# LayerNorm statistics: eight products on TensorE sum the squares, and GpSimd raises to the power -1/2

### Which function is being tuned?

```python
def conformer_conv(x, norm_g, pw1_w, pw1_b, dw_w, dw_b, ln_g, ln_b, pw2_w, pw2_b):
    a, b = jnp.split(rmsnorm(x, norm_g) @ pw1_w + pw1_b, 2, axis=-1)
    h = a * jax.nn.sigmoid(b)
    h = lax.conv_general_dilated(
...
    h = jax.nn.silu(layernorm(h, ln_g, ln_b))
    return h @ pw2_w + pw2_b
```

### What was edited?

VectorE no longer adds the squared tiles. TensorE multiplies each of the eight tiles by `mean_w` and accumulates in `bank[1]`: four products after the first half of the squares, four after the second. ScalarE copies the variance plus 1e-6 out of the bank (Identity instead of Sqrt). GpSimd raises the 256 columns to the power -0.5, with the exponent read from one column of `nhalf`; VectorE's reciprocal is gone. The power stands in GpSimd's program ahead of the roots of the first FFN's norm.

```diff
@@ gpsimd
+            pool.wait_ge(var_ready, 1)
+            nc.gpsimd.tensor_tensor(softf[:, S:2 * S], softf[:, 0:S], nhalf[:, 0:1].broadcast_to([P, S]),
+                                    ALU.pow).then_inc(rows_ready, 1)
             root(FFN0)
@@ scalar
             sc.wait_ge(stat_done, 2)
-            nc.scalar.activation(softf[:, 0:S], bank[1][:, 0:S], ACT.Sqrt, bias=eps_col[:, :]).then_inc(std_ready, 1)
+            nc.scalar.activation(softf[:, 0:S], bank[1][:, 0:S], ACT.Identity, bias=eps_col[:, :]).then_inc(var_ready, 1)
@@ vector
-            for j in range(2):
-                ve.wait_ge(squared, j + 1)
-                x = nc.vector.tensor_tensor(actf[:, D * j:D * j + 512], actf[:, D * j:D * j + 512],
-                                            actf[:, D * j + 512:D * j + D], ALU.add)
-                if j == 0:
-                    x.then_inc(halved, 1)
-            ve.wait_ge(halved, 1)
-            link(x)
-            link(nc.vector.tensor_tensor(actf[:, 0:512], actf[:, 0:512], actf[:, D:D + 512], ALU.add))
-            nc.vector.tensor_tensor(actf[:, 0:S], actf[:, 0:S], actf[:, S:2 * S], ALU.add).then_inc(squares_summed, 1)
-            ve.wait_ge(std_ready, 1)
-            link(nc.vector.reciprocal(softf[:, S:2 * S], softf[:, 0:S]))
+            ve.wait_ge(rows_ready, 1)
@@ tensor
-            te.wait_ge(squares_summed, 1)
-            mm(bank[1][:, 0:S], mean_w[:, :], actf[:, 0:S], start=True, stop=True).then_inc(stat_done, 1)
+            for j in range(2):
+                te.wait_ge(squared, j + 1)
+                for q in range(4):
+                    x = mm(bank[1][:, 0:S], mean_w[:, :], actf[:, D * j + S * q:D * j + S * q + S],
+                           start=j == q == 0, stop=j == 1 and q == 3)
+            x.then_inc(stat_done, 1)
             te.wait_ge(small_loaded, 16 * 6)
```

More of the change, by code:

```diff
@@ L236, in build_kernel @@
         squared = sem("squared")
-        squares_summed = sem("squares_summed")
-        halved = sem("halved")
-        std_ready = sem("std_ready")
+        var_ready = sem("var_ready")
+        rows_ready = sem("rows_ready")
         normed = sem("normed")
```

### What did one profiled run look like?

The page is one execution under the profiler, slowest core; times in us unless marked ns, Lnnn a source line. Parts: engine busy times, 40 slices in busy tenths (PEclk is TensorE's granted clock), DMA queues, the critical chain, the costliest instruction groups (busy, mean ns, idle before and its releaser), DMA issues.

```text
span 1176.5 us, 17460 instructions
## 1 busy us (share of the span) xinstructions
PE 1108.6 (94%) x7303; PEld 989.8 (84%) x7303; DVE 665.4 (57%) x1104; ACT 548.7 (47%) x888; POOL 64.7 (5%) x102
## 2 busy tenths in 40 slices
PE   6997899999999977999999979999999999999997
PEld 6996589999989954789999979899667888999996
DVE  3999555445445489454555556646454454555554
ACT  5871354444443478354433445535344544444442
POOL 3000073000010000000000010000000000000000
PEclk9999899999999899799999999999899999999999
DMA  8740146566673600546666553654215424555640
GB/s 230 226 128 8 57 123 179 181 204 180 187 151 97 227 1 2 170 135 185 192 195 180 179 179 101 206 179 130 86 40 173 138 80 143 180 193 174 206 144 36
DMA packets 188313, 170.76 MB, mean 145 GB/s; under 512 B 15398, under 2 KB 164006, under 8 KB 188234
## 3 DMA queue, kind: packets, MB, share of 16 engines
q1 hardware_dynamic: 187128, 167.20, 46.4%
q10 hardware_dynamic: 1010, 2.43, 0.6%
q0 software_dynamic: 96, 0.02, 0.0%
HBM read 168.58 MB, written 1.05 MB: 144 GB/s over the span
## 4 chain that ended last, share of the span: by engine, by line
PE 79%; DVE 13%; ACT 3%; POOL 1%; issue 1%; POOLq 0%; ACTq 0%; DVEq 0%
PE bank L1461 24%; PE bank L1462 24%; PE bank L1463 24%; DVE v L1018 5%; DVE split_lo L936 2%; PE bank L1476 1%; ACT scaled L586 1%; DVE soft L1155 1%; DVE soft L1136 1%; PE bank L1639 1%; PE bank L1827 1%; POOL msq L501 1%; PE bank L1826 1%; POOL rstd L504 1%; DVE h L968 0%
## 5 line engine op out<-in xcount | busy, mean ns | idle before, releaser
L936 DVE TENSOR_TENSOR split_lo<-raw,split_hi 128x2048 fp32r<-128x2048 f32 (+1 forms) x157 | 356.1, 2270 | 240.4 <-ACT split_hi L568 240.3
L1461 PE MATMUL bank<-xn_hi,split_hi 128*128 128x256 f32 x1440 | 411.2, 286 | 3.2 <-DVE xn_lo L953 3.1
L1462 PE MATMUL bank<-xn_lo,split_hi 128*128 128x256 f32 x1440 | 408.6, 284 | 0.0
L1463 PE MATMUL bank<-xn_hi,split_lo 128*128 128x256 f32 x1440 | 408.5, 284 | 0.0
L568 ACT ACTIVATE split_hi<-raw 128x2048 fp32r<-128x2048 f32 (+1 forms) x157 | 296.4, 1890 | 148.6 <-PE bank L1463 142.2
L1461 PEld LDWEIGHTS bank<-xn_hi,split_hi 128*128 128x128 f32 x1440 | 277.4, 193 | 7.0 <-issue 5.3
L1462 PEld LDWEIGHTS bank<-xn_lo,split_hi 128*128 128x128 f32 x1440 | 277.5, 193 | 1.3
L1463 PEld LDWEIGHTS bank<-xn_hi,split_lo 128*128 128x128 f32 x1440 | 277.4, 193 | 0.0
L1461 PE MATMUL bank<-split_hi,ffa_hi 128*128 128x512 f32 x320 | 124.9, 390 | 0.0
L1462 PE MATMUL bank<-split_lo,ffa_hi 128*128 128x512 f32 x320 | 124.9, 390 | 0.0
L1463 PE MATMUL bank<-split_hi,ffa_lo 128*128 128x512 f32 x320 | 124.5, 389 | 0.0
(11 more groups left out here) (257 smaller groups left out, 1042.5 us busy)
## 6 DMA issues: line engine op xcount, KB each, us to landing
raw<-in_ffn_w_in SPq DMA_DIRECT2D x88, 512.0 KB, 5.1
raw<-in_w_ff SPq DMA_DIRECT2D x32, 1024.0 KB, 5.2
raw<-in_ffn_w_out SPq DMA_DIRECT2D x22, 1024.0 KB, 4.9
raw<-in_w_in SPq DMA_DIRECT2D x14, 1024.0 KB, 5.2
raw<-in_a_pw_w SPq DMA_DIRECT2D x16, 512.0 KB, 6.9
raw<-in_w_xkv SPq DMA_DIRECT2D x8, 1024.0 KB, 5.3
raw<-in_a_pw_w SPq DMA_DIRECT2D x4, 1024.0 KB, 5.2
raw<-in_b_w_in SPq DMA_DIRECT2D x4, 1024.0 KB, 6.7
```

Of the source, the lines that this page charges most:

```text
L936: return nc.vector.tensor_tensor(dst, src, hi.bitcast(F32), ALU.subtract)
L1461: mm(dst, left[0], right[0], start=start, stop=False)
L1462: mm(dst, left[0], right[1], start=False, stop=False)
L1463: return mm(dst, left[1], right[0], start=False, stop=stop)
```

### What were the times without the change?

| | |
|---|---|
| median of 3 runs | 1180.0 us |
| lowest, highest | 1174.27, 1182.57 us |
| the profiled execution | 1178.26 us, span 1176.5 us |
| busy share of TensorE, VectorE, ScalarE, GpSimd | 94%, 57%, 47%, 5% |
| mean granted clock of TensorE | 0.973 of full speed |

### What was predicted before the run?

The prediction took the LayerNorm's chain of waits, one engine at a time, as the bound. Its terms, 3 + 45.4 - 1.8, add about 46 us, giving 1226 us, range 1194 to 1234.

### Did it help?

Change in run time: +3.6%.

| | before | after |
|---|---|---|
| median | 1178.52 us (6 runs, 1174.27 to 1182.57) | 1221.17 us (6 runs, 1212.85 to 1225.18) |
| ratio after / before | | 1.0359, 95% interval 1.0329 to 1.0389 |
| the profiled execution, its span | 1178.26 us, 1176.5 us | 1212.85 us, 1211.0 us |
| GpSimd busy | 64.7 us | 107.4 us |

The account below looks back on a forecast made before the run.

Parts of the forecast that it names:

- The price by column: GpSimd's power in the LayerNorm: 568 ns for one column, 176 ns per further column, about 45.4 us on 256.
- The rival that was named against it: GpSimd's power runs as wide loops go, some 2 us; change costs about 3 us, time 1183 us; no separate chance given.
- Nothing overlaps it: In the LayerNorm stretch nothing runs beside the chain, so every microsecond added or saved is one of the whole time.
- The eight products: TensorE's products replacing four adds: 5.1 to 9.8 us, sum ready 0.8 to 5.5 us later, 3 us taken.
- The sum: Whole change in the LayerNorm stretch: 3 + 45.4 - 1.8, about 46 us more.
- the terms 3 + 45.4 - 1.8: LayerNorm stretch: 3 us for the eight products, 45.4 for the power on GpSimd, less 1.8 for the reciprocal.

### Why was the prediction right?

**The main cause.** The kernel is slower because the inverse root of 256 columns, as a power on GpSimd, takes 41.1 us in a stretch where every other engine waits for it; VectorE's reciprocal took 1.75 us there. With the power put into the kernel alone, and the sums left on VectorE, the kernel took 1217.63 us, where the kernel before took 1176.58 in the same series; with the power replaced by a multiplication of the same columns on the same engine, which leaves the inverse root out, 1176.44 us, no more than before.

**The price by column, worked out from the kernel before.** This step carried the prediction, and it held. One column had cost 568 ns and eight 1798 ns, so 176 ns were put on each further column and 45.4 us on 256. Measured were 41.1 us on 256 columns and 20.7 on 128, 159.4 ns for a column: the short lengths gave a price about a tenth too high. The rival that was named against it, a power that takes some 2 us because wide loops on GpSimd do, did not come: the multiplication of 256 columns took 0.61 us, the power 67 times that. The Trainium skill, "GPSIMD Engine Reference", section 3.1 "Elementwise — side-by-side cycle accounting", puts a two-input tensor_tensor add on GpSimd at about 2.6 cycles for an element, at 1.2 GHz. By that page an estimate for 256 columns is 256 x 2.6 / 1.2 = 555 ns. The trace agrees for the multiplication, with 612 ns, a tenth more; the power's 41.1 us is another matter, and the section has no price for it.

**Nothing overlaps it.** The forecast put every microsecond of the power on the whole time, as no engine had other work there. Right: in the trace after, TensorE, VectorE and the transfers were idle from 124 to 160 us, and ScalarE too; pw2 began at 163.40, where it had begun at 125.14. The half clock with which pw2 then starts was there before as well.

**The eight products.** Here the size was off. An added 3 us were put on them, from a range of 0.8 to 5.5 that took TensorE's passes at the prices of the trace before. After the change they took 3.72 us at full clock, and the variance was ready 0.6 us sooner than by the adds, counted from the end of the first half of the squares. With the products alone in the kernel, they met half clock (granted 0.50), took 5.83 us, and it was 1.5 us later; that kernel took 0.32% (0.16 to 0.49) more than before. With the power on half of the columns it was again 0.6 us sooner, and with the multiplication 1.1 us later. So two of four traces lie inside the range, near its low end, and two below it. The low end was set too high, for it came from three products that took 1.92 us while the clock fell (1.00 up to 112 us, 0.55 from 112 to 114); the same three took 1.56 us after the change, at 1.00.

**The sum.** About 46 us were forecast (the terms 3 + 45.4 - 1.8 make 46.6) and 42.65 measured (1226 against 1221.17 us). Part of that closeness is luck. In the profiled executions the change costs 38.3 us up to the norm behind pw2, the power and the products each being some 4 us cheaper than forecast. Another 4 us of the difference of the medians were not forecast, and the traces do not show them: by the profiled executions alone the change costs 34.6 us.

**What stays open.** The six runs after spread from 1212.85 to 1225.18 us, and their spans go with the mean granted clock: 1211.0 us at 0.965, 1223.3 us at 0.953. Where the slower ones lose those 12 us the single trace doesn't show. The spread was 9.0 us with the power alone and 10.9 with half of its columns, and less in the kernels without a long power (8.3 and 4.9 before, in two series; 7.0 with the products alone, 4.8 with the multiplication). So it may belong to the change in part, but these are few runs, and none shows how. In the profiled pair the attention stage, which is the same in both kernels, took 157.5 us before and 153.8 after, because TensorE was held at half clock for longer near its end (some 13 us before, some 6.5 after): a few microseconds move there without the change.

### What carries over to other kernels?

- Before a function moves to another engine, look for it there in the trace at two lengths: the difference gives its price by element, and one short call hides it. Here 568 ns on one column looked harmless, and 256 columns cost 41 us.
- GpSimd's price hangs on the function: the multiplication's 0.61 us on 256 columns said nothing of the power's 41.1. Powers belong there on a column or two off the main path, not on 256 columns that every engine waits for.
- In a chain in which one engine works at a time, taking out steps gains at most their own length: here all that the change could remove between the squares and the normalising was 5.6 us, and one long link outweighed it seven times.

### What did the runs show of the hardware that was not expected?

- The power on GpSimd (fp32, 128 partitions, exponent -0.5) is close to linear in its columns: 568 ns for 1, 1.8 us for 8, 20.7 us for 128, 41.1 us for 256.
- The same eight products took 3.72 us in one trace and 5.83 in another, with the granted clock at 1.00 and at 0.50 when they began, though the work ahead of them was the same. In a third trace the clock was 1.00 when they began and fell to 0.50 while they ran, and they took 5.41. An estimate for a short burst of products behind a wait should carry both levels.
